# Probabilities of an attention tile scaled directly behind their exponentials, and the first four blocks of conditioning weights loaded in rows of 2 KB

### What does this kernel compute?

```python
mod = (cond @ ada_w[l] + ada_b[l]).reshape(B, 6, D_MODEL)      # ada_w: 1024 x 6144
sh1, sc1, g1, sh2, sc2, g2 = [mod[:, j] for j in range(6)]
h = _modulate(x, sh1, sc1)                                     # rmsnorm(x) * (1 + sc1) + sh1
x = x + g1 * _hybrid_mixer(h, ...)                             # RWKV-7, HGRN2 and latent attention
h = _modulate(x, sh2, sc2)
x = x + g2 * _conv_glu_ffn(h, ...)

# attention branch, 8 heads
s = (q_nope @ k_nope^T + q_rope @ k_rope^T) * MLA_SCALE
s = where(k_pos <= q_pos, s, NEG_BIG)
p = softmax(s, axis=-1)
o = p @ v
```

### Which lines change?

In the opening the eight groups are now four blocks of 512 columns, in the order 0, 2, 1, 3, each loaded as two groups of 512 rows by 512 columns (2 KB of a row per descriptor). A group still has 1 MB. Per block there is one copy of the sums (512 wide), one turn into four columns and one addition of the bias, where there were two of each at half the width. DVE scales and shifts four parts of x at a time, and makes the low part of the first weights ahead of the last four low parts of x; ACT makes the high part of these weights ahead of the last four high parts of x.

In the attention stage DVE now scales the probabilities of a tile right after that tile's row maximum (waiting there for its exponential). Before, it scaled tile t at the start of step t, in front of the row maximum of tile t+2 and behind the read-outs of the step before. One step of the projections also moves from behind the first two scores to ahead of them.

```diff
-    for _ in range(8):
-        ada_group()
+    for blk in OPEN_BLOCKS:                                   # (0, 2, 1, 3)
+        for k0 in (0, 4):
+            group("ada", [(ada[:, k0:k0 + 4, 512 * blk:512 * (blk + 1)], 0, 512)], 4, 512)
...
-        POINTS += [9, 2, 4, 2, 2, 1, 1, 1, 1] + [0, 0, 2, 2] + [1, 0, 1, 0, 1, 1] + [4]
+        POINTS += [9, 2, 4, 2, 2, 1, 1, 1, 1] + [0, 0, 3, 1] + [1, 0, 1, 0, 1, 1] + [4]
...
-            def mod_row(n):
+            def open_row(g):
...
+                b, half = g // 2, g % 2
...
+                for k in range(4):
+                    q = pe.matmul(ps[b % 2][STRIP * k:STRIP * (k + 1), :], condw[:, 4 * half + k, :], by_k(g)[:, k, :],
+                                  start=half == 0, stop=half == 1)
...
-                for m in range(2):
-                    q = pe.matmul(ps[6 + n % 2][:, m:m + 1], sums[:, n % 2, P * m:P * (m + 1)], ones[:, 0:1], start=True, stop=True)
+                for m in range(4):
+                    q = pe.matmul(ps[6 + b % 2][:, m:m + 1], OPEN_SUMS[:, b % 2, P * m:P * (m + 1)], ones[:, 0:1], start=True, stop=True)
...
-            for n in range(8):
-                mod_row(n)
-                if n:
-                    mod_col(n - 1)
-            mod_col(7)
+            for b in range(len(OPEN_BLOCKS)):
+                open_row(2 * b)
+                if b:
+                    mod_col(b - 1)
+                open_row(2 * b + 1)
+            mod_col(len(OPEN_BLOCKS) - 1)
...
+            open_copy(0)
+            for b in range(1, len(OPEN_BLOCKS)):
+                open_copy(b)
+                shift_or_high(b - 1)
+            stage(0)
+            shift_or_high(len(OPEN_BLOCKS) - 1)
...
-            read_mod(MOD_ORDER[7])
-            for d in (6, 7):
-                h_value(d)
-            for d in (6, 7):
-                h_low(d)
-            w_low(0)
+            for half in range(2):
+                read_mod(2 * half)
+                read_mod(2 * half + 1)
+                for d in range(4 * half, 4 * half + 4):
+                    h_value(d)
+                if half:
+                    w_low(0)
+                for d in range(4 * half, 4 * half + 4):
+                    h_low(d)
...
+            def scale(t):
+
+                s2 = t % 2
+                dve.wait_ge(sem("prob"), t + 1)
+                link(dve.reciprocal(small[:, 54 + s2:55 + s2], small[:, 50 + s2:51 + s2]))
+                dve.tensor_scalar(PRB[:, s2, :], PRB[:, s2, :], small[:, 54 + s2:55 + s2], None, mul
+                                  ).then_inc(sem("prob_scaled"), 1)
+
             row_max(0)
             row_max(1)
+            scale(0)
+            scale(1)
             point()
-            for h in range(HEAD_TILES):
-                s2 = h % 2
-                dve.wait_ge(sem("prob"), h + 1)
-                link(dve.reciprocal(small[:, 54 + s2:55 + s2], small[:, 50 + s2:51 + s2]))
-                dve.tensor_scalar(PRB[:, s2, :], PRB[:, s2, :], small[:, 54 + s2:55 + s2], None, mul
-                                  ).then_inc(sem("prob_scaled"), 1)
-                if h + 2 < HEAD_TILES:
-                    row_max(h + 2)
+            for t in range(HEAD_TILES):
+                if t + 2 < HEAD_TILES:
+                    row_max(t + 2)
+                    scale(t + 2)
                 point()
-                if h > HALO_TILES:
-                    copy_heads(h - 1 - HALO_TILES)
+                if t > HALO_TILES:
+                    copy_heads(t - 1 - HALO_TILES)
```

More of the change, by code:

```diff
@@ L102, in make_constants @@
     return np.concatenate(list(c.values()), 1), at, np.concatenate(hg, 1)
+OPEN_BLOCKS = (0, 2, 1, 3)
 CONST_F, CONST_AT, CONST_I = make_constants()
@@ L278, in trunk @@
         sums = flat(outs[:, 8:12, :]).rearrange("p (n d) -> p n d", n=2)
+        OPEN_SUMS = flat(outs[:, 4:12, :]).rearrange("p (n d) -> p n d", n=2)
         VALID, VROW = GATES[:, 5, :], arena[0:1, 24, :]
@@ L351, in trunk @@
         POOL_KEYS = 5
-        MOD_ORDER = [0, 4, 1, 5, 2, 6, 3, 7]
-        SHIFT_ORDER = [2 * g + m for g in MOD_ORDER if g < 4 for m in range(2)]
+        N_OPEN = 2 * len(OPEN_BLOCKS)
         units = [i for i, t in enumerate(tiles) if t[0] in ("rw", "f", "i", "ckv", "kr")]
@@ L373, in trunk @@
         release = {}
-        for n, g in enumerate(MOD_ORDER):
-            release[g] = ("mod_row", n + 1)
+        for g in range(N_OPEN):
+            release[g] = ("mod_row", g + 1)
         two_group = 0
@@ L483, in load @@
                     sp.dma_start(by_k(g)[:, :, off:off + w], src).then_inc(sem(landed[g][0]), 16)
-            early = MOD_ORDER
             for name, r0, n in rows:
@@ L492, in _ @@
             sp.dma_start(VROW, a["valid"].rearrange("(o t) -> o t", o=1)).then_inc(sem("ld_valid"), 16)
-            load(early[0])
-            load(early[1])
+            load(0)
+            load(1)
             uq = a["mla_w_uq"][0].rearrange("(k p) (h n) -> p k h n", p=P, n=QK)
@@ L498, in _ @@
             g_of = lambda kind, arg: tiles[tile_at[kind, arg]][2]
-            for g in early[2:] + list(range(len(MOD_ORDER), len(groups))):
+            for g in range(2, len(groups)):
                 load(g)
@@ L717, in x_tile, with mod_col @@
                 q.then_inc(sem("xt_turned"), 1)
-            def mod_row(n):
-                if n == 0:
+            def open_row(g):
+                b, half = g // 2, g % 2
+                if g == 0:
                     pe.wait_ge(sem("small_set"), 2)
[L723 to L731, removed]
+                if b >= 2:
+                    pe.wait_ge(sem("mod_row_copied"), b - 1)
+                pe.wait_ge(sem(landed[g][0]), landed[g][1])
+                for k in range(4):
+                    q = pe.matmul(ps[b % 2][STRIP * k:STRIP * (k + 1), :], condw[:, 4 * half + k, :], by_k(g)[:, k, :],
+                                  start=half == 0, stop=half == 1)
+                q.then_inc(sem("mod_row"), 1)
+            def mod_col(b):
+                if b >= 2:
+                    pe.wait_ge(sem("mod_read"), b - 1)
+                if b == 1:
                     pe.wait_ge(sem("small_read"), 3)
-                pe.wait_ge(sem("mod_row_copied"), n + 1)
-                for m in range(2):
-                    q = pe.matmul(ps[6 + n % 2][:, m:m + 1], sums[:, n % 2, P * m:P * (m + 1)], ones[:, 0:1], start=True, stop=True)
+                pe.wait_ge(sem("mod_row_copied"), b + 1)
+                for m in range(4):
+                    q = pe.matmul(ps[6 + b % 2][:, m:m + 1], OPEN_SUMS[:, b % 2, P * m:P * (m + 1)], ones[:, 0:1], start=True, stop=True)
                 q.then_inc(sem("mod_col"), 1)
@@ L1242, in _, with open_copy, shift_or_high @@
             act.wait_ge(sem("small_read"), 3)
[L1244 to L1255, removed]
+            def open_copy(b):
+                act.wait_ge(sem("mod_row"), 2 * b + 2)
+                if b >= 2:
+                    act.wait_ge(sem("mod_col"), b - 1)
+                act.activation(OPEN_SUMS[:, b % 2, :], ps[b % 2], ACT.Copy).then_inc(sem("mod_row_copied"), 1)
+            def shift_or_high(b):
+                blk = OPEN_BLOCKS[b]
+                if blk < 2:
+                    act.wait_ge(sem("mod_read"), b + 1)
+                for d in range(4 * (blk % 2), 4 * (blk % 2) + 4):
+                    if blk < 2:
                         act.activation(SHIFT[:, d, :], VALID, ACT.Copy, scale=mod[:, d:d + 1]).then_inc(sem("shift_masked"), 1)
@@ L1553, in copy_x, with read_mod @@
                 dve.tensor_copy(xn[:, d, :], ps[2 + d % 4]).then_inc(sem("xt_copied"), 1)
[L1555 to L1561, removed]
+            def read_mod(b):
+                blk = OPEN_BLOCKS[b]
+                dve.wait_ge(sem("mod_col"), b + 1)
+                c = slice(4 * blk, 4 * blk + 4)
+                q = dve.tensor_tensor(mod[:, c], ps[6 + b % 2][:, 0:4], vec[:, c], add)
+                if blk >= 2:
                     link(q)
@@ L1580, in h_value @@
             def h_value(d):
-                dve.wait_ge(sem("mod_read"), MOD_ORDER.index(4 + d // 2) + 1)
-                dve.wait_ge(sem("shift_masked"), SHIFT_ORDER.index(d) + 1)
+                dve.wait_ge(sem("mod_read"), 2 * (d // 4) + 2)
+                dve.wait_ge(sem("shift_masked"), d + 1)
                 dve.wait_ge(sem("xt_copied"), d + 1)
@@ L1947, in copy_heads @@
                 dve.tensor_copy(outs[:, 8 + m, W - ROWS:W], ps[6 + m % 2][:, 0:ROWS]).then_inc(sem("oc_copied"), 1)
-            row_max(0)
-            row_max(1)
-            point()
-            for h in range(HEAD_TILES):
-                s2 = h % 2
-                dve.wait_ge(sem("prob"), h + 1)
+            def scale(t):
+                s2 = t % 2
+                dve.wait_ge(sem("prob"), t + 1)
                 link(dve.reciprocal(small[:, 54 + s2:55 + s2], small[:, 50 + s2:51 + s2]))
@@ L1957, in _ @@
                                   ).then_inc(sem("prob_scaled"), 1)
-                if h + 2 < HEAD_TILES:
```

(14 more changed lines are left out.)

### Where does the old version spend its time?

How to read it: one execution, slowest core, us unless ns; L and a number is a source line. 1 busy time by engine, 2 the same in 40 slices (tenths; PEclk the granted TensorE clock), 3 DMA queues, 4 the chain that set the end, 5 groups by cost and what they waited for, 6 DMA issues and landing times.

```text
span 587.7 us, 15098 instructions; the slowest of 8 cores (571.7 to 587.7 us)
## 1 busy us (share of the span) xinstructions
PE 512.2 (87%) x6736; PEld 359.1 (61%) x6736; DVE 280.7 (48%) x616; ACT 176.4 (30%) x315; POOL 45.6 (8%) x30
## 2 busy tenths in 40 slices
PE   0756999899979899999789987999886897999994
PEld 0534876676757577767666755667443554676763
DVE  0637377664473435336434661495953212344431
ACT  4346225223430333133213411244642021211110
POOL 0001231140011000200300002000100000000000
PEclk9975999899997999999899987899996896999998
DMA  8989472424624652771286129107849999799920
GB/s 220 267 260 303 133 187 71 144 72 123 168 74 122 207 176 74 235 221 58 74 281 181 50 89 267 64 2 143 309 140 319 311 309 364 226 322 325 377 112 18
DMA packets 91574, 108.70 MB, mean 185 GB/s; under 512 B 11100, under 2 KB 65910, under 8 KB 91511
## 3 DMA queue, kind: packets, MB, share of 16 engines
q1 hardware_dynamic: 90791, 105.52, 59.1%
q10 hardware_dynamic: 720, 2.23, 1.4%
HBM read 107.48 MB, written 0.26 MB: 183 GB/s over the span
## 4 chain that ended last, share of the span: by engine, by line
PE 72%; DVE 13%; SPq 4%; ACT 4%; DMA 4%; issue 3%; DVEq 0%; ACTq 0%
PE bank L671 15%; PE bank L676 8%; PE bank L618 7%; PE bank L619 5%; PE bank L620 5%; PE bank L627 5%; PE bank L594 3%; SPq L483 3%; PE bank L602 3%; DMA wring<-in_ada_w 3%; PE bank L823 2%; PE bank L860 2%; PE bank L839 2%; PE bank L912 1%; PE bank L1039 1%
## 5 line engine op out<-in xcount | busy, mean ns | idle before, releaser
L618 PE MATMUL bank<-hhi,whi 128*128 128x512 f32 (+1 forms) x152 | 66.3, 436 | 8.6 <-DVE wlo L1577 5.0
L568 POOL TENSOR_TENSOR wlo<-wring,whi 128x1024 fp32r<-128x1024 f32 (+1 forms) x18 | 41.7, 2323 | 318.8 <-ACT whi L1171 318.8
L619 PE MATMUL bank<-hlo,whi 128*128 128x512 f32 (+1 forms) x152 | 61.4, 404 | 0.0
L620 PE MATMUL bank<-hhi,wlo 128*128 128x512 f32 (+1 forms) x152 | 61.1, 402 | 0.0
L671 PE MATMUL bank<-arena,late 128*64 128x256 f32 x352 | 43.2, 395 | 1.2 <-issue 1.2
L627 PE MATMUL bank<-hwin,wring 128*128 128x128 f32 (+1 forms) x240 | 38.2, 316 | 3.5 <-ACT arena L1204 2.8
L627 PEld LDWEIGHTS bank<-hwin,wring 128*128 128x128 f32 x240 | 33.8, 220 | 8.4 <-ACT arena L1204 3.1
L618 PEld LDWEIGHTS bank<-hhi,whi 128*128 128x128 f32 (+1 forms) x152 | 29.2, 192 | 14.3 <-DVE wlo L1577 5.0
L1171 ACT ACTIVATE whi<-wring 128x1024 fp32r<-128x1024 f32 (+1 forms) x19 | 19.2, 1030 | 53.3 <-PE bank L620 26.9
L671 PEld LDWEIGHTS bank<-arena,late 128*64 128x64 f32 x352 | 24.9, 141 | 15.2 <-issue 4.9
L620 PEld LDWEIGHTS bank<-hhi,wlo 128*128 128x128 f32 (+1 forms) x152 | 29.3, 193 | 7.3
(11 more groups left out here) (355 smaller groups left out, 899.8 us busy)
## 6 DMA issues: line engine op xcount, KB each, us to landing
wring<-in_w_in SPq DMA_DIRECT2D x20, 1024.0 KB, 11.2
wring<-in_ada_w SPq DMA_DIRECT2D x19, 1024.0 KB, 8.7
arena<-in_ffn_w_up SPq DMA_DIRECT2D x36, 512.0 KB, 12.2
wring<-in_w_in SPq DMA_DIRECT2D x16, 512.0 KB, 5.4
arena<-in_ffn_w_down SPq DMA_DIRECT2D x7, 1024.0 KB, 13.2
arena<-in_ada_w SPq DMA_DIRECT2D x5, 1024.0 KB, 15.5
arena<-in_w_out SPq DMA_DIRECT2D x4, 1024.0 KB, 14.0
wring<-in_ffn_w_up SPq DMA_DIRECT2D x8, 512.0 KB, 13.6
```

Of the source, the lines that this page charges most:

```text
L568: pool.tensor_tensor(split_part(wlo, u, i), by_k(g)[:, :, m0:m1], split_part(whi, u, i).bitcast(F32), ALU.subtract).then_inc(sem("w_lo"), 1)
L618: pe.matmul(o, hi[:, k, :], hhi[:, k, :], start=k == 0, stop=False)
L619: pe.matmul(o, hi[:, k, :], hlo[:, k, :], start=False, stop=False)
L620: q = pe.matmul(o, lo[:, k, :], hhi[:, k, :], start=False, stop=k == depth - 1)
```

### What were the times without the change?

| | before |
|---|---|
| median of 3 runs | 588.16 us (586.88 to 590.09) |
| profiled execution | 589.74 us |
| its span, slowest core | 587.7 us (cores 571.7 to 587.7) |
| PE busy | 512.2 us, 87% |
| DVE busy | 280.7 us, 48% |
| ACT busy | 176.4 us, 30% |
| chain that ended last | PE 72%, DVE 13%, SPq 4%, ACT 4%, DMA 4%, issue 3% |
| DMA | 108.70 MB, mean 185 GB/s |

### What was predicted before the run?

TensorE was taken to set the attention stage's pace and bound the later stages, with waits for scaling and opening weights on the chain. 588.2 - 6.5 (6 waits, 0.5 clock) - 3 (opening) = 578.7 us, range 573.5 to 583.5.

### What happened to the run time?

New time over old: 0.971, so faster.

| | before | after |
|---|---|---|
| median | 587.52 us (584.08 to 590.09, 4 runs) | 569.88 us (568.26 to 572.97, 4 runs) |
| profiled execution, its span on the slowest core | 589.74 us, 587.7 us | 568.26 us, 566.2 us |
| spans of the eight cores | 571.7 to 587.7 us | 557.8 to 566.2 us |
| mean granted TensorE clock of a core | 0.928 to 0.951 | 0.955 to 0.969 |

The change made the kernel faster by 17.6 us: the ratio is 0.971, 95% interval 0.9644 to 0.9775. All times and ranges here leave out the executions in which the cores of a die ran longer at a lower granted clock. What is said of a stage is read from one profiled execution of each kernel.

The account below looks back on a forecast made before the run.

Parts of the forecast that it names:

- The waits in the attention stage: Attention stage: TensorE stands some 7 us before transposes until VectorE has scaled the probabilities; 6 us are saved.
- new waits: Attention stage: about 1 us of waiting expected once each tile is scaled a step earlier.
- The clock in the attention stage: Attention stage: transposes ran at the lower clock after idle time; up to 2 us could return, 0.5 counted.
- The opening: Start of the kernel, up to the first projection: sooner weights against a coarser end, a net 3 us saved.
- weights that land sooner: Opening: 2 KB rows should bring the 8 MB of weights in sooner, worth perhaps 2 to 4 us.
- a coarser end: Opening, behind the last group: product, four columns, four scalings, copies and weight splitting, 10 us in series.
- the 14.6 us that the prediction read: Opening before the change: from the end of TensorE's weight wait at 40.47 us, through three groups, to first projection at 55.11.
- The gain lasts to the end: Later stages: bound by TensorE with weights arriving ahead of need, so the gain should last.
- The strongest way to the other side: Attention stage and opening: projection banks freed late, opening 3 us longer, 590 us; slower was given 0.03.

### Why was the prediction right in direction and too small?

The forecast was 578.7 us, in 573.5 to 583.5; the time was 569.88 us against 587.52.

The forecast added 6 us for waits of TensorE in the attention stage, 0.5 us for its clock and 3 us for the opening. What follows gives the mean of the eight cores in one execution of each kernel, unless a core is named.

**The main cause of the gain** is that VectorE scales a tile's probabilities a step earlier, so that TensorE no longer stands before the transposes of each tile and, with that, keeps its clock. With this part alone the kernel took 575.67 us, 10.9 us less than the kernel before measured beside it. The stage from the last rotated query product to the last product with the values went from 34.6 to 25.1 us, TensorE's idle time in it from 7.4 to 1.0 us, and its busy time for the same products from 27.2 to 24.0 us. The new opening is the smaller part: with it alone the kernel took 581.48 us, 5.1 us less, and in the changed kernel the first projection product starts at 48.0 us instead of 54.6.

- **The waits in the attention stage: right.** The prediction added up the idle time of TensorE ahead of the transposes, 7 us, took off 1 us for new waits, and forecast 6 us. Measured 6.4 us. The kernel after has 0.84 us of new waits of VectorE for an exponential in each step, but TensorE has other products then, and only 0.27 us at the first tile and 0.74 at the last are left as waits of its own.
- **The clock in the attention stage: a term that failed by its size, 0.5 us against 3.2.** The prediction saw transposes that took 1.11 us instead of 0.66, said that up to 2 us could come back, and counted 0.5. Measured: 3.2 us of busy time, and 5.0 us on the slowest core (29.1 to 24.1). On that core the granted clock was 0.51 for 13.5 us, the level of 1.2 GHz; it fell 1.8 us behind a wait of 1.64 us, so that the wait of 2.10 us ahead of the slow transposes, which the prediction took for their cause, came when the clock was already low. On five other cores in the same execution the clock was 0.95 over the whole stage. The idle time itself did that: with the old order of the scaling and the new opening, and with unneeded transposes in the waits, the clock was 1.00 on all eight cores and the stage took 32.0 us instead of 34.8, with more work. The mis-sized term was taken from the duration of single rows. A window of the stage gives it at once: busy time times granted clock is 23.6 us (29.1 x 0.81), so by this estimate some 5.5 us of the busy time on that core were the slow clock's. The Trainium skill says in "Perfetto Trace Analysis", under "Matmul Optimizations", that the matmul engine scales its power with its utilization, so that matmuls should run back to back; the trace agrees, with a granted clock of 0.81 before on the slowest core and 1.00 after.
- **The opening: the term that failed by most, 3 us against 6.6.** The prediction took 2 to 4 us for weights that land sooner, set a coarser end against it, "10 us in series", and took a net of 3. What it had wrong is how much sooner the last group lands: its product starts at 39.3 us instead of 45.7, 6.4 us earlier. With the same blocks loaded in 1 KB rows it starts at 42.4 us, so the wider rows give 3.1 us (318 against 298 GB/s), inside the 2 to 4 us that were forecast. The other 3.3 us had no term in the sum. They came with the rest of the new opening, in which the DMA engines work 1.00 to 1.03 of the time between 17 and 38 us even with 1 KB rows, against 0.90 to 0.98 before; why they paused before stays open. The coarser end is 8.7 us in series, beside 8.9 us behind the last group before: of the 14.6 us that the prediction read, 5.7 were two earlier groups, worked off no faster than the next one landed. That evenness is owed to the order of the splitting. With the first weights split behind the last low parts of x, as it was, the chain grows to 10.8 us; doing it ahead of them saves 2.1 us and pays for the 1.9 us that the coarser blocks cost. For the rows, the Trainium skill says in "Perfetto Trace Analysis", under "What 'DMA-bound' means", that large descriptors are what matters where the DMA engines are the bound. The trace agrees: at a busy share of 1.00 to 1.03 either way, 2 KB moved 318 GB/s and 1 KB 298.
- **The gain lasts to the end: right.** From the end of the attention stage to the end of the kernel it is 123.6 us before and 123.5 after.
- **The strongest way to the other side** (VectorE, held by each exponential, frees the projection banks late and TensorE waits there; the opening longer by 3 us; 590 us) didn't come about: TensorE has 1.0 us of idle time in the whole stage, on the slowest core in two waits for a scaled tile and none for a bank.
- **The range was too narrow** for a kernel whose time is that of the slowest of eight cores. Between the first projection and the attention stage, in code that the change leaves alone, a core of the kernel before takes 361 to 373 us, at a granted clock of 0.97 to 0.95. The missed 8.8 us are 3.6 in the opening, 2.7 by the clock, 0.4 in waits and 1.7 in this middle stretch, which no part of the change explains; 0.4 us are left over. The 1.7 us are of one execution of each kernel, and by themselves they aren't shown to be a gain.

The step of the projections that was moved ahead of the first scores was worth nothing: with it put back alone the kernel took 569.65 us, and the stage 24.7 us instead of 25.1.

### What carries over to other kernels?

When waits on TensorE are taken away, price the clock with them: take the granted clock of the whole stage on every core, not the duration of one product, since busy time times (1 - clock) is an estimate of what may come back: 5.5 us here on the slowest core, where 5.0 did, and 2.9 on the mean, where 3.2 did. When a producer's result lies ready and its consumer waits, look for the engine in between that has its step queued behind something later; moving the step cost nothing here, as TensorE had work during its new waits of 0.84 us. When steps become coarser, compare the chain behind the last arrival with the same chain of before, and let the work that releases the next stage go first in it, which gave 2.1 us here. And read when the last transfer lands before and after, apart from the width of its rows: half of the earlier landing here had another source.

### What did the runs show of the hardware that wasn't expected?

- In a stage of 33.2 to 38.5 us with six waits of TensorE, the longest of them 2.1 us, the granted clock fell to half on all eight cores. The time at half clock differed, with the same program and the same waits: the clock over the stage was 0.95 on five cores, which makes some 3 us by estimate, and 0.86, 0.81 and 0.78 on three, the second of them with 13.5 us at 0.51. What decides how long it lasts stays open.
- Added work shortened a stage: 36 unneeded matmuls in its waits took it from 34.8 to 32.0 us.
- With the DMA engines busy all the time in both cases, rows of 2 KB moved 318 GB/s per core and rows of 1 KB, in twice as many transfers, 298, with all eight cores loading at once.
